# Two stages of an attention kernel joined into one program, with two value products moved behind score steps

**Profile.** The page is one execution under the profiler, slowest core; times in us unless marked ns, Lnnn a source line. Parts: engine busy times, 40 slices in busy tenths (PEclk is TensorE's granted clock), DMA queues, the critical chain, the costliest instruction groups (busy, mean ns, idle before and its releaser), DMA issues. The chain is left out here.

```text
span 729.4 us, 11509 instructions; the slowest of 8 cores (713.9 to 729.4 us)
## 1 busy us (share of the span) xinstructions
PE 635.1 (87%) x4427; PEld 567.4 (78%) x4427; DVE 415.6 (57%) x691; ACT 344.1 (47%) x657; POOL 80.4 (11%) x49
## 2 busy tenths in 40 slices
PE   2977998988859999999999992999988989999695
PEld 1976998987748899997888872878766879887584
DVE  4553663647626643999999902467644535443343
ACT  4443564557545642244442111566655847556141
POOL 0000000000011210103024511120040420000000
PEclk9999998999978999999999996899999999999698
DMA  8899685434130551223234388999500210000261
GB/s 215 258 220 247 188 247 162 148 101 160 44 109 29 140 150 71 77 93 114 74 98 133 126 195 188 225 259 251 130 11 0 87 31 1 1 2 2 88 230 58
DMA packets 92596, 90.49 MB, mean 124 GB/s; under 512 B 8735, under 2 KB 81871, under 8 KB 91134
## 3 DMA queue, kind: packets, MB, share of 16 engines
q1 hardware_dynamic: 92542, 89.75, 44.2%
HBM read 66.18 MB, written 22.50 MB: 122 GB/s over the span
## 5 line engine op out<-in xcount | busy, mean ns | idle before, releaser
L453 PE MATMUL p_ps<-h_hi 128*128 128x256 f32 (+1 forms) x240 | 72.6, 303 | 12.6 <-DVE p_stage L657 5.1
L1495 DVE TENSOR_TENSOR_SCAN c_rem<-c_rem,c_hidden 128x2064 f32<-128x2064 f32 (+1 forms) x16 | 54.0, 3390 | 40.3 <-ACT c_rem L1451 31.7
L453 PE MATMUL p_ps<-h_lo,h_hi 128*128 128x256 f32 (+1 forms) x240 | 70.6, 294 | 0.0
L453 PE MATMUL p_ps<-h_hi,h_lo 128*128 128x256 f32 (+1 forms) x240 | 70.2, 293 | 0.0
L453 PEld LDWEIGHTS p_ps<-h_hi 128*128 128x128 f32 x240 | 47.8, 199 | 14.0 <-issue 10.3
L1006 PE MATMUL b_ps<-h_hi,b_w_hi 128*128 128x416 f32 (+1 forms) x160 | 56.5, 353 | 0.4 <-DVE b_stage L1159 0.4
L1117 DVE TENSOR_SCALAR_CACHE_REDUCE plain_ki<-b_score,b_mids 128x2064 f16<-128x2064 f32 x24 | 56.5, 2355 | 0.0
L1006 PE MATMUL b_ps<-h_hi,b_w_lo 128*128 128x416 f32 (+1 forms) x160 | 56.4, 353 | 0.0
L1006 PE MATMUL b_ps<-h_lo,b_w_hi 128*128 128x416 f32 (+1 forms) x160 | 56.3, 352 | 0.0
L1006 PE MATMUL b_ps<-b_w_hi,h_hi 128*128 128x512 f32 (+1 forms) x136 | 53.9, 396 | 1.3 <-DVE b_stage L1159 1.3
L1006 PE MATMUL b_ps<-b_w_hi,h_lo 128*128 128x512 f32 (+1 forms) x136 | 53.5, 394 | 0.0
(11 more groups left out here) (245 smaller groups left out, 1505.3 us busy)
## 6 DMA issues: line engine op xcount, KB each, us to landing
p_xt<-in_x SPq DMA_DIRECT2D x16, 512.0 KB, 5.9
plain_h_hi<-in_w_own SPq DMA_DIRECT2D x15, 512.0 KB, 6.2
plain_h_lo<-in_w_own SPq DMA_DIRECT2D x15, 512.0 KB, 7.0
h_hi<-s_k_c SPq DMA_DIRECT2D x14, 516.0 KB, 19.2
s_k_c<-b_stage SPq DMA_DIRECT2D x32, 208.0 KB, 2.4
key_raw<-in_w_key SPq DMA_DIRECT2D x8, 512.0 KB, 4.2
s_v_c<-plain_h_lo SPq DMA_DIRECT2D x16, 256.0 KB, 2.8
plain_h_lo<-in_w_out SPq DMA_DIRECT2D x8, 512.0 KB, 12.1
```

The source lines that it names most:

```text
L453: ins = nc.tensor.matmul(out, w, h, start=k == 0 and j == 0, stop=k == KT - 1 and j == 2)
L1495: nc.vector.tensor_tensor_scan(r[:, ::-1], r[:, ::-1], hidden[:, NKEY - n:][:, ::-1], 1.0, ALU.mult, ALU.max).then_inc(scanned, 1)
```

**Timings so far.**

| | before |
|---|---|
| median of 3 runs | 730.11 us (727.34 to 732.53) |
| profiled execution | 731.25 us |
| its span, slowest core (core 6) | 729.4 us |
| spans of the 8 cores | 713.9 to 729.4 us |
| TensorE busy | 635.1 us (87%) |
| VectorE busy | 415.6 us (57%) |
| ScalarE busy | 344.1 us (47%) |
| GpSimd busy | 80.4 us (11%) |
| bytes moved | 90.49 MB, mean 124 GB/s |

**Task.**

```python
def dsa_mixer(...):                   # head group A; per block of 128 queries
    rel = relu(einsum('bqhd,bsd->bqhs', qi, k_idx) * D_IDX ** -0.5)
    score = where(admissible, einsum('bqh,bqhs->bqs', wi * H_IDX ** -0.5, rel), -inf)
    _, idx = lax.top_k(score, 256)    # then softmax attention on the chosen keys
    ...
def swa_sink_mixer(...):              # head group B; window attention
    ...
def stick_breaking_mixer(q, k, v, pos):   # head group C; 8 heads of 64
    z = jnp.einsum('bqhd,bshd->bhqs', qb, k).astype(jnp.float32) * D_HEAD ** -0.5
    causal = (pos[None, :] < qpos[:, None])[None, None]
    sp = jnp.where(causal, jax.nn.softplus(z), 0.0)
    tail = lax.cumsum(sp, axis=3, reverse=True)
    a = jnp.exp(jnp.where(causal, z - tail, -jnp.inf))
    return jnp.einsum('bhqs,bshd->bqhd', a.astype(v.dtype), v)

h = concatenate([meta (16), x (2048)]); proj = rmsnorm(h) @ w_in      # 1024 wide, float32
y = concatenate([dsa * silu(g_a), swa * silu(g_b), stick * silu(g_c)])
out = rmsnorm(h + y @ w_out)
```

**Change tried.** Stages two and three become one program in one block and share their tiles. The value products of the last two tiles leave the second stage's order: TensorE makes one after score step 0 and the other after score step 1 of the stick-breaking attention. The score row of the late query block moves into the place of the first head's keys (which later holds the output of the stage), so the first head's keys go to a place of their own and the second head's to the place of the index keys. Both, the queries pair by pair, and the causal mask are loaded between the stores of the value tiles 7 to 14. The values of the previous row go to four buffers in the place of used tokens, and all 17 differences are waited for tile by tile. The queries of the stick-breaking attention lie pair by pair in memory. The backward scan becomes two instructions: one over the 1,024 keys of the half that the mask covers, and one over the keys below, with a broadcast zero in place of the mask. Much of the diff is the indentation of what is now one block; the core of it is below.

```diff
+PREVIOUS = 4
+PREVIOUS_FROM = 5
+LATE = 2
...
-    put(len(due))
-    script.append(("evac", len(prods) - 1))
...
+    put(len(due) - LATE * PARTS)
+    script.append(("evac", len(prods) - LATE - 1))
...
+        return (places["row"], plain["first_keys"])[g][:, 0:group_keys(g)]
+    def product_bank(u):
+        return ps[:, 2 * SLOTS + (u + RING - len(prods)) % RING, :]
...
+        return plain["h_lo"][:, KT // 2 + k % PREVIOUS, 0:BANK]
...
+    def load_early(sp, k):
+        if k == 7:
+            sp.wait_ge(w_lo_done, len(tiles) + 1)
+            sp.dma_start(early_in["hidden"], t["stick_hidden"]).then_inc(early_in["hidden_in"], 16)
+        elif k == 8:
+            sp.wait_ge(pe_unit, len(units))
+            for g in (1, 0):
+                load_query_pair(sp, scr["q_c"][g], early_in["queries"][g][0], 0, early_in["q_in"][g][0])
+        elif k == 9:
             wait_keys_stored(sp)
+            sp.wait_ge(row_read, 1)
+            load_stick_keys(sp, scr, 0, first_keys, early_in["kc_in"][0])
+        elif k == 10:
+            store_choice(sp, 1)
+        elif k == 12:
+            sp.wait_ge(sel_st, 16)
+            store_choice(sp, 0)
+            load_stick_keys(sp, scr, 1, ki, early_in["kc_in"][1])
+        elif k == 13:
+            sp.wait_ge(sel_st, 16 * GROUPS)
+            for m in range(1, HEADS // 2):
+                load_query_pair(sp, scr["q_c"][1], early_in["queries"][1][m], m, early_in["q_in"][1][m])
+        elif k == 14:
+            for m in (1, 2):
+                load_query_pair(sp, scr["q_c"][0], early_in["queries"][0][m], m, early_in["q_in"][0][m])
...
+        if c == PREVIOUS_FROM:
+            for k in range(PREVIOUS):
+                previous_values(sp, k)
+        elif c == PREVIOUS_FROM + 1:
+            previous_values(sp, PREVIOUS)
+        sp.dma_start(scr["v_c"][c0:c0 + n, :].rearrange("p (k n) -> p k n", k=4),
+                     value_place(plain, w_raw, c)).then_inc(v_st[c % 2], 16)
+        if c > PREVIOUS_FROM:
+            previous_values(sp, c - 1)
+        load_early(sp, c)
...
+    def late_product(pe, n):
+        for part in range(PARTS):
+            product(pe, len(prods) - LATE + n, part)
+    def late_high_part(act, n):
+        high_part(act, len(prods) - LATE + n)
+    def late_store(sp, n):
+        store(sp, len(prods) - LATE + n)
+        if n == LATE - 1:
+            previous_values(sp, TILES - 1)
...
+    kc = [first_keys, ki[:]] + [h_hi[:, h, :] for h in range(2, HEADS)]
...
+        for n in range(LATE):
+            seam.late_store(sp, n)
+        load_query_pair(sp, scr["q_c"][0], queries[0][3], 3, q_in[0][3])
+        load_stick_keys(sp, scr, 2, kc[2], kc_in[2])
+        seam.wait_values_stored(sp)
+        for g in range(GROUPS):
+            last = group_keys(g) - 1
+            sp.dma_start(v_last[:, g, :], scr["v_c"][last, :].rearrange("(m p) -> p m", p=P),
+                         allow_slow_non_contiguous=True).then_inc(vlast_in, 16)
+        sp.dma_start(gate[:], scr["gate"][:, :, 8:12, :].rearrange("g p c q -> p g c q")).then_inc(gate_in, 16)
+        for h in range(3, HEADS):
+            load_stick_keys(sp, scr, h, kc[h], kc_in[h])
...
+            if u >= SLOTS:
+                pe.wait_ge(act_unit, u - SLOTS + 1)
+            else:
+                seam.wait_scores_taken(pe)
+            pe.wait_ge(kc_in[h], 32)
+            pe.wait_ge(q_in[g][h // 2], 32)
...
+            if s < LATE:
+                seam.late_product(pe, s)
...
+            if u == 0:
+                seam.wait_choice_made(act)
+                seam.wait_keys_stored(act)
...
+            if s < LATE:
+                seam.late_high_part(act, s)
...
+            upper, lower = rem[s % REMS][:, n - HALF:n], rem[s % REMS][:, 0:n - HALF]
+            dve.wait_ge(act_unit, first_unit[s + 1])
+            nc.vector.tensor_tensor_scan(upper[:, ::-1], upper[:, ::-1], hidden[:, ::-1], 1.0,
+                                         ALU.mult, ALU.max).then_inc(upper_done, 1)
+            dve.wait_ge(upper_done, s + 1)
+            nc.vector.tensor_tensor_scan(lower[:, ::-1], lower[:, ::-1], nothing[:, 0:n - HALF], upper[:, 0:1],
+                                         ALU.mult, ALU.max).then_inc(scanned, 1)
...
+        row, mask, _ = sb("row", [P, group_keys(0)]), sb("mask", [P, HALF], BF16), sb("gap0", [P, NKEY - group_keys(0) - HALF // 2])
+        stage, _ = sb("stage", [P, 2, 2, BANK]), sb("gap1", [P, NKEY - 4 * BANK])
+        w_hi, w_lo = sb("w_hi", [P, KT, 4, P], F32R), sb("w_lo", [P, KT, 4, P], F32R)
...
+    rem = [ctx.enter_context(nc.sbuf_tensor(f"m_rem{i}", [P, NKEY], F32)) for i in range(3)]
+    pT = ctx.enter_context(nc.sbuf_tensor("m_pT", [P, T_BUFS, BANK], F32))
+    pT_meta = ctx.enter_context(nc.sbuf_tensor("m_pT_meta", [P, META_BUFS, P], F32))
+    gate = ctx.enter_context(nc.sbuf_tensor("m_gate", [P, GROUPS, 4, P], F32))
```

More of the change, by code:

```diff
@@ L11 @@
+from collections import namedtuple
 from contextlib import ExitStack
@@ new lines, in keys_and_choice, with sb, sem @@
+    put(len(due) - LATE * PARTS)
+    script.append(("evac", len(prods) - LATE - 1))
+    def sb(name, shape, dt=F32):
+        return ctx.enter_context(nc.sbuf_tensor("b_" + name, shape, dt))
+    def sem(name):
+        return ctx.enter_context(nc.semaphore("b_" + name))
+    ps = ctx.enter_context(nc.psum_tensor("b_ps", [P, 8, BANK], F32))
+    w_hi, w_lo, stage, mask = (places[n] for n in ("w_hi", "w_lo", "stage", "mask"))
+    pow2 = sb("pow2", [P, ROUNDS])
+    ones = sb("ones", [P, 1])
+    ext = sb("ext", [P, GROUPS, 8])
@@ new lines, in store @@
+    def store(sp, u):
+        kind, m, c = prods[u]
+        sp.wait_ge(hi_out, u + 1)
+        if kind == "k":
+            sp.wait_ge(lo_out, keys_until[u + 1])
+            c0, n = keys_of(c)
+            for part in range(2):
+                dst = scr["k_c"][part, 2 * m:2 * m + 2, :, c0:c0 + n].rearrange("k d n -> (k d) n")
+                sp.dma_start(dst, stage[:, u % STAGES, part, 0:n]).then_inc(stored[u % STAGES], 16)
+            return
+        c0, n = key_tile(c)
+        if c == PREVIOUS_FROM:
[8 more added lines that the diff above has]
+        load_early(sp, c)
@@ new lines, in high_part @@
+    def high_part(act, u):
+        kind, _, c = prods[u]
+        act.wait_ge(prod_done, u + 1)
+        if kind == "k" and u >= STAGES:
+            act.wait_ge(stored[u % STAGES], stored_until(u - STAGES))
+        bank, st = product_bank(u), stage[:, u % STAGES, 0, :]
+        if kind == "k":
+            n = keys_of(c)[1]
+            ins = nc.scalar.activation(st[:, 0:n].bitcast(F32R), bank[:, 0:n], ACT.Copy)
+        else:
+            n = key_tile(c)[1]
+            if c == 0:
+                act.wait_ge(meta_zeroed, 1)
+            ins = nc.scalar.activation(value_place(plain, w_raw, c), bank[0:n].rearrange("p (k n) -> p k n", k=4), ACT.Copy)
+        ins.then_inc(hi_out, 1)
@@ new lines, in _, with load_w @@
+    @block.sync
+    def _(sp):
+        def load_w(n):
+            sp.wait_ge(w_hi_done, n)
+            sp.wait_ge(w_lo_done, n)
+            sp.dma_start(w_raw[:], t["w_key"][n]).then_inc(w_in, 16)
+        for dst, src in ((mask[:], t["key_mask"]), (pow2[:], t["halves"])):
+            sp.dma_start(dst, src).then_inc(const_in, 16)
+        for what, i in script:
+            if what == "split":
+                load_w(i + 1)
+            elif what == "evac":
+                store(sp, i)
+            elif what == "idx" and i + 1 == after_group[1]:
+                sp.wait_ge(pe_unit, after_group[1])
+                load_queries(sp, scr["q_i"][0], qi, qi_in)
@@ new lines, in _, with fill @@
+    @block.tensor
+    def _(pe):
+        def fill(n):
+            g, h, c0, c1 = units[n]
+            if n == 0:
+                for i in range(2):
+                    pe.wait_ge(c_stored[i], 48 * ((LAT_PAIRS - i + 1) // 2))
+            if g == 0:
+                pe.wait_ge(qi_in, 32)
+            if n >= SLOTS:
+                pe.wait_ge(added, n - SLOTS + 1)
+            for half, a, b in halves(c0, c1):
+                for part in range(2):
+                    ins = nc.tensor.matmul(slot(n)[:, half, :], qi[:, part, h, :], ki[:, a:b], start=part == 0, stop=part == 1)
+            ins.then_inc(pe_unit, 1)
+        for what, i in script:
+            if what == "idx":
+                fill(i)
+            elif what == "part":
+                product(pe, *i)
@@ new lines, in _, with split_weights, rectify, count @@
+    @block.scalar
+    def _(act):
+        def split_weights(n):
+            if n >= 1:
+                act.wait_ge(w_in, 16 * n)
+            if n >= 4:
+                act.wait_ge(prod_done, CHUNKS * (n - 3))
+            nc.scalar.activation(w_hi[:, :, n % 4], w_raw[:], ACT.Copy).then_inc(w_hi_done, 1)
+        def rectify(n):
+            act.wait_ge(pe_unit, n + 1)
+            nc.scalar.activation(slot(n), slot(n), ACT.Relu).then_inc(act_unit, 1)
+        def count(k):
+            act.wait_ge(mid_ready, k + 1)
```

(141 more changed lines are left out.)

854 lines of the change are left out of this document (319 added, 535 removed).

**Predicted.** The prediction took TensorE to bound the kernel where the change acts: 16.5 us from the earlier start, less 7 for key waits and 1 for the split scan, gives 8.5, taken as 10, so 720 us, range 712.5 to 727.

**Outcome.** The edit saved 0.58% of the run time.

| | before | after |
|---|---|---|
| median | 729.97 us | 726.05 us |
| ratio after/before | | 0.9942, 95% interval 0.9922 to 0.9961 |
| span of the profiled execution, slowest core | 729.4 us (core 6) | 725.5 us (core 2) |
| mean span of the 8 cores | 721.8 us | 716.1 us |
| VectorE busy | 415.6 us | 422.0 us |

The kernel became faster by 4 us, 0.6%, where 10 were forecast. A few executions of either kernel, in which one die ran at a lower clock, are left out of every ratio in this document, though not of the medians.

The account below looks back on a forecast made before the run.

Parts of the forecast that it names:

- TensorE bounds the seam: Between stages two and three, value products fill TensorE, 78 matmuls in 18 us; it then idles 5.35 and 10.31 us.
- the start moves by 16.5 us: First transposes of stage three, after two score steps and two late products, come at 442 against 458.8, 16.5 us earlier.
- 7 us given back to the third and fourth heads' keys: Early in stage three, TensorE waits for keys that can be requested only after the second late product; 7 us charged.
- 1 us for the split scan: Two dependent scan instructions add a tenth or two of a microsecond to each of 16 steps; TensorE waits 1 us.
- 8.5 us taken as 10: Total gain of 8.5 us, a little more if the fourth head's keys come sooner; 10 us was taken.
- The rival way to no gain: Key loads stay late on full DMA engines, third and fourth heads cost 16 us, clock falls: 731 us; no chance given.
- The forecast of more than 1%: Whole kernel faster by over 1%, chance 0.69; within 1% had 0.27, slower by over 1% 0.04.

**Why the prediction was right in direction and wrong in size.**

The main cause of the measured outcome: the change does bring the stick-breaking attention forward by 17 us, but the transfers that feed it come forward by less, 0 to 6 us, so most of the lead is spent in waits. On the mean of the cores the stage gives back 12 us, 5.2 between the first transposes and step 4, the first that reads the third head's keys, and 6.9 after it. The costliest of these that no step of the prediction had is the wait for the softmax stages' gates, about 4.2 us: with their transfer moved ahead of the 19 small ones that stood before it on the queue, and nothing else, the kernel took 720.59 us (ratio 0.9876) where the changed kernel has 0.9942.

- **TensorE bounds the seam, and the start moves by 16.5 us: right.** (By its own figures, 458.8 less 442, it would be 16.8.) On the mean of the cores the first transposes came 23.0 us after the last product and now come 6.0 us after as much work. The idle 5 us ahead of the stage and the 10 to 12 us for the second head's keys are gone on every core. The choice of keys was made in time.
- **7 us given back to the third and fourth heads' keys (its heads 2 and 3): near in size, by luck in part, as the wait that was seen was another.** TensorE stood still for 5.05 to 8.5 us at this place, but for the clearing of two small buffers, which GpSimd does only after the last value difference, itself at the end of product, store, reload and subtraction. The prediction did not look at GpSimd's order. The keys' wait was real and hidden behind it: with the clearing moved to VectorE the kernel took 727.01 us (0.9952), no better, and TensorE stood 3.9 to 6.3 us ahead of step 4 instead. With the clearing moved and the gates first it was 722.80 us (0.9892), and with the third head's keys asked for 9 us earlier on top, that wait vanished, others came one step later, and the kernel took 724.70 us (0.9923). So the stage is held here by several chains that all begin at the last product, and removing one shows the next.
- **1 us for the split scan: the term was mis-sized, by three to four times.** Split in the kernel before alone, it cost 4.5 us (ratio 1.0061, 1.0040 to 1.0082), by 3.0 us of the stage in the trace. The prediction took a tenth or two per step, and took most of it as hidden. A split adds a quarter of a microsecond to a step by itself, but 1.9 us more where the second scan falls beside GpSimd's multiplication of the gates, as in the last step. TensorE's wait for that scan was followed by 3.4 us at the lower clock (granted 0.50) on six of eight cores, at 1.6 us on five of them. Putting one scan back in the early block's 8 steps, with the gates first, gave 717.79 us (0.9829).
- **Missing: the gates, put at nothing.** The prediction stopped at the fourth head's keys and gave no reason why the transfers behind them would come in time. ScalarE takes the sigmoid of the softmax stages' gates near the end of the stage, in step 14 of steps 0 to 15. Before, they had landed 1.5 us ahead of need; now ScalarE needs them 11.1 us earlier and they land 5.9 us earlier, on the mean of the cores. TensorE lost 2.0 to 6.2 us to this, and the removal measured 4.2 us of the stage and 0.66% of the time, near 5 us.
- **8.5 us taken as 10.** The sum was rounded up for the case that the fourth head's keys come sooner. No row stood behind that, and no measured term makes it up.
- **The rival way to no gain**, late keys that eat 16 us, named the right resource, the transfers' queue, but counted only the keys on it.

The sum by what was measured, on the mean of the cores: 17.0 for the start, less 5.2 at the clearing and the third head's keys, less 4.2 for the gates, less 2.7 for what is left after step 4, of which one scan in the early steps takes off 1.9. That is 5 us (their spans say 5.7, the time of the slowest core 4), in place of 16.5 - 7 - 1, taken as 10. The forecast of more than 1% had 0.69 and did not come; the time lay within the range.

The way of the last value is long because it goes to memory and back in two transfers, one after the other. The Trainium skill, in "DMA: Bandwidth & Descriptors", section "Two DMAs through the same engine are not ordered", says that the issuer has to wait for the first transfer's semaphore before it issues one that depends on it. The trace agrees in so far as this kernel does just that and pays for it: on core 0 the last value's store was issued at 433.5 us and landed at 436.9, its reload was issued at 437.0, and the third head's keys, on the same queue, only at 438.7.

**What to carry to other kernels.**

Bringing computation forward pays only as far as its inputs come forward with it: follow not just the first load behind the seam, but the whole stream of the queue, up to the last consumer that was supplied just in time. List every instruction that sits in program order behind a newly lengthened chain, on every engine, the idle ones too; a 0.3 us clearing here held TensorE for 5 to 8 us. And a wait that is removed may have had another in its shadow, so price the second longest chain before the edit. A wait has a second price, too: compare the granted clock of the stretch behind it, for a wait that moves can move the slow stretch from idle time into work.

**What the runs showed of the hardware.**

- Cutting one backward scan in two costs about what the second instruction takes whatever its length: a scan of 16 keys takes 0.25 us with GpSimd still, so 1,024 and 16 keys took 2.58 us where 1,040 took 2.32.
- VectorE and GpSimd lengthen each other. A scan of 1,040 keys takes 2.38 us alone and 3.24 us beside a value subtraction, which itself takes 1.28 us alone and 2.18 to 3.31 us beside a scan. Core 0 after the change:

```profile
429.34 2.18 POOL L1048 TENSOR_TENSOR plain_h_lo<-plain_h_lo 128x512 f32<-128x512 f32 x1 [5.55 <-DMA plain_h_lo<-s_v_c]
430.47 3.24 DVE L1577 TENSOR_TENSOR_SCAN m_rem<-m_rem,c_zero 128x1040 f32<-128x1040 f32 x1
...
465.64 3.34 POOL L1441 TENSOR_TENSOR m_gate<-m_gate,plain_first_keys 128x1024 f32<-128x1024 f32 x1 [24.25 <-ACT plain_first_keys L1517]
466.86 2.17 DVE L1577 TENSOR_TENSOR_SCAN m_rem<-m_rem,c_zero 128x16 f32<-128x16 f32 x1
```

  Beside the multiplication of the gates a scan of 16 keys takes 2.17 us instead of 0.25, so a short instruction between two long ones is not cheap by its length. The Trainium skill says in "SBUF — State Buffer", section "Terms", that the two engines share a pair of ports which one of them holds for a full instruction while the other blocks; these rows agree: the scan of 16 keys starts 1.2 us after the multiplication and ends within 0.1 us of it, at 469.03 against 468.98 us.
- With the transfers' engines fully busy (share 1.01 from 465 to 490 us), the issue of a single transfer can take long: 24.51 us for one half of the banded queries on core 2. So the order of issue on the queue, and not the moment at which a place comes free, set when the gates were asked for: moved ahead of the small ones, they were asked for 16.7 us earlier on that core.
- A stretch of 3.4 us at the lower of TensorE's two clock levels (1.2 instead of 2.4 GHz, granted 0.50), in which the engine has work, costs 1.6 to 1.7 us. With the gates first alone, the same stage of the same program takes 74.9 us from step 4 to its end on the two cores without such a stretch, and 76.4 to 76.6 us on the six with one. Just before it, on core 0, TensorE had waited 1.70 us for a scan and 1.0 us for a copy; the same wait for the scan stood on the two cores that kept their clock.
